# A chunked RWKV-7 kernel: packed scratch tiles moved by many small DMAs, and the state chain moved from ScalarE to VectorE

## The chip, the cores and the metric

One core of one Trainium2 chip runs the whole program. The metric is device time in microseconds (us), the median of several runs. A change of about 0.2% (4 us) can be told from none.

## The reference, cut to what matters

The input is a residual stream x of 1024 positions by 2048 channels. One combined projection feeds two groups of heads, an RWKV-7 group of 16 heads and a sliding-window attention group of 16 heads; both are gated, joined and projected back.

```python
h = rmsnorm(x, norm_gain[l])
proj = (h @ w_in[l]).astype(f32)                 # 2048 -> 6528 columns
p_rwkv, p_attn = proj[..., :RWKV_COLS], proj[..., RWKV_COLS:]
y_rwkv = rwkv7_group(p_rwkv, ...)
y_attn = swa_sink_alibi_group(p_attn, attn_sinks[l].astype(f32))
mix = jnp.concatenate([y_rwkv, y_attn], axis=-1).astype(x.dtype)
x = x + mix @ w_out[l]
return rmsnorm(x, final_gain)

# rwkv7_scan, per head, state S is 64 x 64
def step(S, inp):
    r_t, w_t, k_t, v_t, kk_t, b_t = inp
    sa = -jnp.einsum('bhvk,bhk->bhv', S, kk_t)
    S = S * w_t[:, :, None, :] + sa[..., None] * b_t[:, :, None, :] + v_t[..., None] * k_t[:, :, None, :]
    y = jnp.einsum('bhvk,bhk->bhv', S, r_t)
    return S, y
```

## The kernel before

The projections are computed in tiles of 128 output channels by 512 positions (a half of the sequence). A tile is four *quarters*. A quarter is 12 matmuls of 128x128 by 512 columns (line 1120): weights and x are split into a high and a low part, and three products are summed. The two parts of a weight come from ScalarE (`w_hi`, line 525) and from VectorE or GpSimd (`w_lo`, lines 719 and 505), four quarters ahead of TensorE; SyncE loads `w_raw` into three buffers.

Everything else is written into this stream of quarters by hand. There are 16 *intervals* of 24 quarters, one for each pair of heads in each half. `current(gq)` gives, for quarter gq, the intervals that are active and the step `at` in each. Each engine runs one loop over the quarters and does, in its own queue's order, what belongs to `at`: `channels(j, at)` prepares interval j, and `recurrence(j - 1, at)` works on the one before. All engines run their queues in order and wait on counting semaphores, so a wait holds back all that stands behind it on that engine.

The recurrence is done in 8 chunks of 64 positions. For each chunk a 64x64 unit triangular matrix I + L has to be inverted. These are the steps that matter here:

- `at` 2: SyncE stores the masked L of all 16 matrices (8 pairs of head and 128-block, 2 chunk parities) to a scratch tensor in device memory. `at` 3: it reads the 16x16 diagonal blocks back as 64 partitions of 256 elements (`sub_l`).
- `at` 4: GpSimd inverts the 64 diagonal blocks by 15 pairs of multiply and subtract (`inverses`) and makes a transposed copy. `sub_done` counts it.
- `at` 8: SyncE stores the inverses (X) and their transposes (XT). `at` 9: it fetches them into `x16` and `x16_t`, in the layout of 64x64 matrices with zeros off the diagonal blocks. `x_back` counts the fetches.
- `at` 12: TensorE waits for `x_back` and begins to join the blocks (line 1264, `from_chunks(6, masked_l, x16)`); further products follow at 14 to 18.
- `at` 19: TensorE computes the transition matrices `mt` and the chunks' own contributions; from `at` 20 on, the *state chain* takes the state through 8 chunks. Its even steps stand in the middle of a quarter (`between`), its odd ones at the start of the next quarter.
- `at` 24: outputs from the states; at 25 to 35 their normalization and gating, and the store of the result to the scratch tensor MIX (line 375).

In the scratch tensors of before each 64x64 matrix has a slot of `BLOCK_STEP` = 64 * 64 + 64 elements. With that step the 16x16 diagonal blocks of all matrices lie at one constant distance, so that two views of the same memory serve: `whole(name)` takes the full matrices and `diagonal(name)` the 64 blocks. What lies off the diagonal in X and XT is zeroed once at the start (`x_zero`, line 421).

In the state chain of before the contributions are accumulated in bank 6 of PSUM, each chunk's chain matmul adds the transition of the last state onto its 64 columns (line 1378), and ScalarE copies the sum out, scaled by `pc`, as the next state (line 525, reported under the name `states`).

VectorE's own work near the chain, in `channels`: at 20 it evicts the tile of r (line 737), at 21 it shifts it (752, 753), at 22 it multiplies it by the decay (857), at 23 it makes the bonus product s1 (861), for which TensorE waits at 24 (line 1173). At the start of the second half and of the output projection it also splits 16 pieces of x (`slices`, lines 728 and 731), four per quarter from `at` 22 of that interval on.

Of the kernel before, what the change touches and what calls it, by code (L numbers as in the profile page):

```python
# [10 lines left out]
ALU = mybir.AluOpType  # L11
# [3 lines left out]
P = 128  # L15
# [3 lines left out]
HD = 64  # L19
PAIRS = 8  # L20
# [36 lines left out]

BLOCK_STEP = C * C + C  # L60
# [61 lines left out]
def program(nc, io, scr):  # L122
    with ExitStack() as ctx:
# [68 lines left out]
        gt = pt[:, 0].rearrange("p (b c t) -> p b c t", b=NB, c=2)  # L192
        sub_l = x32[0:BH * 8, 0:4].rearrange("p f (a t) -> p (f a) t", t=SUB)
# [45 lines left out]
        x_zero = sem("x_zero")  # L239
# [8 lines left out]
        h_full, h_read = sem("h_full"), sem("h_read")  # L248
# [22 lines left out]

        def whole(name):

            return scr[name].rearrange("(m r) -> m r", r=BLOCK_STEP)[:, 0:C * C].rearrange("m (s t) -> m s t", t=C)

        def diagonal(name):

            places = scr[name].rearrange("(p r) -> p r", r=BLOCK_STEP * SUB // C)[:, 0:SUB * C]
            return places.rearrange("p (s t) -> p s t", t=C)[:, :, 0:SUB]
# [21 lines left out]
        with nc.Block() as block:  # L301
            @block.sync
            def _(sp):
# [39 lines left out]
                def recurrence(i, at):  # L343
                    if at == 2:
                        sp.wait_ge(a_read, 2 * i + 2)
                        for c in range(2):
                            sp.dma_start(whole("L")[BH * c:BH * (c + 1)].rearrange("m s t -> s m t"),
                                         am[us_rows(c), :, :, c, 1 - c].rearrange("s b h t -> s (b h) t")
                                         ).then_inc(l_out, 16)
                    if at == 3:  # L350
                        sp.wait_ge(l_out, 2 * 16 * (i + 1))
                        sp.wait_ge(lev_full, 5 * i)
                        sp.dma_start(sub_l, diagonal("L")).then_inc(l_in, 16)
                    if at == 8:
                        sp.wait_ge(sub_done, i + 1)
                        if i == 0:
                            sp.wait_ge(x_zero, 4 * 16)
                        sp.dma_start(diagonal("X"), sub_x[:, 0]).then_inc(x_out, 16)
                        sp.dma_start(diagonal("XT"), sub_x[:, 1]).then_inc(x_out, 16)
                    if at == 9:  # L360
                        sp.wait_ge(x_out, 2 * 16 * (i + 1))
# [56 lines left out]
                sp.wait_ge(pool_inited, 1)  # L418
                for c in range(2):
                    for name in ("X", "XT"):  # L420
                        sp.dma_start(whole(name)[BH * c:BH * (c + 1)].rearrange("m s t -> s m t"), x16[us_rows(c)]
                                     ).then_inc(x_zero, 16)
# [27 lines left out]
            def _(pool):  # L450
# [7 lines left out]
                def inverses(i):  # L458
                    pool.wait_ge(l_in, 16 * (i + 1))
                    pool.wait_ge(x_out, 2 * 16 * i)  # L460
# [35 lines left out]
                nc.gpsimd.memset(x16[:], 0.0)  # L496
                nc.gpsimd.memset(state[:], 0.0)
# [25 lines left out]
            def _(act):  # L523
# [131 lines left out]
                def chain(i, m):  # L655

                    act.wait_ge(state_full, NCH * i + m + 1)
                    dst = states[:, m + 1] if m < NCH - 1 else state[:, i % PAIRS]
                    copy(dst, psum[:, 6, m * HD:(m + 1) * HD], pc[:, i % 2, m:m + 1]).then_inc(state_new, 1)

# [21 lines left out]
                for gq in range(QUARTERS):  # L682
                    for j, at in current(gq):
                        if j >= 1 and 21 <= at < 25:
# [779 lines left out]
```

## Time and profile before

| | |
|---|---|
| median of 3 runs | 2005.89 us (2005.13 to 2006.47) |
| the profiled execution's own time | 2006.47 us |
| its span, first to last instruction | 2004.7 us |
| mean granted TensorE clock | 0.992 of full |
| busy: TensorE, its weight loads | 97%, 77% of the span |
| busy: VectorE, ScalarE, GpSimd | 61%, 40%, 18% |
| DMA packets | 208454, of them 114960 under 512 bytes |

The profile names each instruction by its line in the kernel; SPq is SyncE's queue, DVE VectorE, ACT ScalarE, POOL GpSimd, PE TensorE and PEld its weight loads. Where a line is that of a helper, the name of the tile tells the use.

### The profile page before, as it was taken

Reading aid. Unit: us, or ns where it says so; the run is one execution under the profiler, and the core shown is the slowest. Engines: PE = TensorE matmul, PEld = TensorE weight load, DVE = VectorE, ACT = ScalarE, POOL = GpSimd, SP = SyncE. Lnnn points to the kernel's source line nnn. Section 1 sums busy time; section 2 is a strip of 40 time slices with the busy share of each in tenths; the row PEclk is TensorE's granted clock in tenths of the full one; section 3 lists DMA queues with packets and bytes.
Section 4 is the critical chain, followed back from the end, with each engine's and each line's share of the span. In section 5 each row is a group of like instructions: output and inputs, shape, how many; then the busy total and the mean of one; then the engine's idle time right before and its main releaser. Section 6 shows DMA issues by size and latency. Waiting matters only on the chain.

```text
span 2004.7 us, 39462 instructions
## 1 busy us (share of the span) xinstructions
PE 1945.7 (97%) x15982; PEld 1542.9 (77%) x15982; DVE 1231.6 (61%) x2272; ACT 801.1 (40%) x1566; POOL 364.7 (18%) x671
## 2 busy tenths in 40 slices
PE   8999999999999999999999999999999999999994
PEld 5777777778787877777787787878777778887883
DVE  5657575767667576665757676675757664336434
ACT  6443434343434254434343434343434443234220
POOL 0001213031312121012131303121212132111112
PEclk9999999999999999999999999999999999999997
DMA  5533232332323234332323233232323443456542
GB/s 180 175 98 88 71 98 72 94 79 86 90 80 95 75 90 147 99 87 72 98 72 93 73 92 90 79 95 75 90 75 90 154 109 101 123 164 203 157 120 105
DMA packets 208454, 207.25 MB, mean 103 GB/s; under 512 B 114960, under 2 KB 117008, under 8 KB 208272
## 3 DMA queue, kind: packets, MB, share of 16 engines
q1 hardware_dynamic: 208272, 204.73, 36.7%
q8 instruction: 126, 2.06, 0.4%
q14 instruction: 56, 0.46, 0.1%
HBM read 181.08 MB, written 23.59 MB: 102 GB/s over the span
## 4 chain that ended last, share of the span: by engine, by line
PE 89%; DVE 5%; ACT 3%; DMA 2%; issue 1%; DVEq 0%; POOL 0%; SPq 0%; ACTq 0%; POOLq 0%
PE psum L1120 68%; PE psum L1105 3%; PE psum L1273 2%; PE psum L1228 2%; PE psum L1254 2%; PE psum L1189 2%; ACT score L599 2%; PE psum L1264 1%; ACT w_hi L525 1%; PE psum L1378 1%; DVE score L919 1%; PE psum L1340 1%; PE psum L1212 1%; PE psum L1144 1%; DVE w_lo L719 1%; PE psum L1173 1%
## 5 line engine op out<-in xcount | busy, mean ns | idle before, releaser
L1120 PE MATMUL psum<-x_hi,w_hi 128*128 128x512 f32 x2144 | 892.4, 416 | 9.9 <-DVE x_lo L728 7.6
L1120 PE MATMUL psum<-x_hi,w_lo 128*128 128x512 f32 x2144 | 840.3, 392 | 0.0
L1120 PE MATMUL psum<-x_lo,w_hi 128*128 128x512 f32 x2144 | 837.8, 391 | 0.0
L525 ACT ACTIVATE w_hi<-w_raw 128x512 fp32r<-128x512 f32 x536 | 335.1, 628 | 873.3 <-PE psum L1120 864.8
L719 DVE TENSOR_TENSOR w_lo<-w_raw,w_hi 128x512 fp32r<-128x512 f32 x456 | 318.4, 699 | 558.2 <-ACT w_hi L525 543.9
L1120 PEld LDWEIGHTS psum<-x_hi,w_hi 128*128 128x128 f32 x2144 | 403.7, 188 | 129.2 <-issue 30.8
L1120 PEld LDWEIGHTS psum<-x_hi,w_lo 128*128 128x128 f32 x2144 | 403.4, 188 | 89.2
L1120 PEld LDWEIGHTS psum<-x_lo,w_hi 128*128 128x128 f32 x2144 | 404.5, 189 | 78.4 <-issue 8.0
L505 POOL TENSOR_TENSOR w_lo<-w_raw,w_hi 128x512 fp32r<-128x512 f32 x80 | 103.8, 1298 | 504.0 <-ACT w_hi L525 504.0
L462 POOL COPY xt<-sub_ident 64x256 f32<-64x256 f32 x16 | 7.9, 495 | 483.9 <-DMA x<-scratch_L 483.9
L470 POOL TENSOR_TENSOR xt<-xt,x 64x15 f32<-64x15 f32 (+7 forms) x240 | 88.0, 367 | 18.8
L489 POOL TENSOR_TENSOR v<-v,kb 128x512 f32<-128x512 f32 x30 | 39.5, 1317 | 283.1 <-ACT kb L666 283.1
L468 POOL TENSOR_TENSOR x<-x,xt 64x15 f32<-64x15 f32 (+7 forms) x240 | 82.2, 343 | 18.8
L525 ACT ACTIVATE states<-psum,pc 128x64 f32<-128x64 f32 x112 | 35.2, 315 | 107.0 <-PE psum L1378 106.9
L737 DVE TENSOR_TENSOR raw<-psum,rms 128x512 f32<-128x512 f32 x68 | 46.7, 687 | 33.9 <-PE psum L1120 31.5
L476 POOL MEMSET score<- 64x512 f32 x16 | 8.4, 527 | 307.3 <-PE psum L1105 307.1
L599 ACT ACTIVATE score<-score,top 128x256 f32<-128x256 f32 x128 | 63.1, 494 | 0.0
L525 ACT ACTIVATE late<-psum 64x256 f32<-64x256 f32 (+2 forms) x128 | 58.4, 482 | 1.1
L1378 PEld LDWEIGHTS psum<-states,score 128*128 128x128 f32 x256 | 48.5, 190 | 11.1 <-ACT states L525 0.6
L752 DVE TENSOR_TENSOR work<-raw 128x512 f32<-128x512 f32 x48 | 47.7, 994 | 4.5
L956 DVE TENSOR_TENSOR score<-cst,psum 64x256 f32<-64x256 f32 x64 | 26.8, 419 | 37.8 <-PE psum L1332 37.1
L896 DVE SCALAR_TENSOR_TENSOR score<-cst,psum 128x256 f32<-128x256 f32 x128 | 45.1, 415 | 3.5 <-DVE ym L1039 3.4
(238 smaller groups left out, 2019.6 us busy)
## 6 DMA issues: line engine op xcount, KB each, us to landing
w_raw<-in_w_in SPq DMA_DIRECT2D x408, 256.0 KB, 2.7
w_raw<-in_w_out SPq DMA_DIRECT2D x128, 256.0 KB, 2.7
stage<-in_x_t SPq DMA_DIRECT2D x20, 256.0 KB, 3.6
stage<-scratch_MIX SPq DMA_DIRECT2D x19, 256.0 KB, 3.9
scratch_L<-late SPq DMA_DIRECT2D x32, 128.0 KB, 2.6
x<-scratch_X SPq DMA_DIRECT2D x32, 128.0 KB, 3.4
x_t<-scratch_XT SPq DMA_DIRECT2D x32, 128.0 KB, 3.7
scratch_MIX<-sa SPq DMA_DIRECT2D x16, 256.0 KB, 3.1
```

The costliest lines, as they stand in the source:

```text
L468: then(nc.gpsimd.tensor_tensor(t, left, right, ALU.mult))
L470: then(nc.gpsimd.tensor_tensor(rows, rows, t, ALU.subtract))
L505: nc.gpsimd.tensor_tensor(w_lo[x % SPLIT][:], w_raw[x % RAW][:], w_hi[x % SPLIT][:].bitcast(F32), ALU.subtract).then_inc(w_ready_pool, 1)
L525: return nc.scalar.activation(dst, src, ACT.Copy, scale=scale)
L599: nc.scalar.activation(score[:, x], score[:, x], ACT.Exp, bias=top[:, 1, x:x + 1], accum_out=top[:, 2, x:x + 1])
L719: nc.vector.tensor_tensor(w_lo[gq % SPLIT][:], w_raw[gq % RAW][:], w_hi[gq % SPLIT][:].bitcast(F32), ALU.subtract).then_inc(w_ready, 1)
L737: then(nc.vector.tensor_tensor(dst, psum[:, s % 2], rms[s // H1][:], ALU.mult))
L752: then(nc.vector.tensor_tensor(dst, raw[:, 0:HALF], raw[:, 1:HALF + 1], ALU.subtract))
L896: ins = nc.vector.scalar_tensor_tensor(score[:, 2 * bb + hh], dist, -slope, psum[:, 6 + hh, bb * 2 * BT:(bb + 1) * 2 * BT], ALU.mult, ALU.add)
L1105: return nc.tensor.transpose(dst, src, const("ident"))
L1120: mm = nc.tensor.matmul(psum[:, s % 2], wt[gq % SPLIT][:, cols], xx[:, c], start=(c == 0 and wt is w_hi and xx is x_hi), stop=(c == KC - 1 ...
L1378: nc.tensor.matmul(psum[:, 6, m * HD:(m + 1) * HD], mt[:, m], states[:, m], start=False, stop=True, skip_group_check=True).then_inc(state_ ...
```

## The change

Two things are changed together.

The scratch tensors L and X become packed: only the 16x16 diagonal blocks are stored, each block of 16 positions (f = 0 to 7, in partitions 16f to 16f + 15) by its own DMA. L is stored by 8 DMAs instead of 2. X and its transpose go out in one DMA from `sub_x`, and come back by 24: for each f one into x16 and two into x16_t. The zeroing at the start goes; instead `x16_t` is cleared in its own memory by GpSimd, as `x16` was already.

In the state chain the contributions are no longer accumulated with the transition. VectorE multiplies them all by `pc` in one operation into a new tile `fresh` (at 19, between the making of `mt` and of `gt`). Each chain matmul writes columns 0 to 63 of bank 7 alone, and VectorE, not ScalarE, makes the next state as `psum * pc + fresh` in one operation. Its steps stand in VectorE's order ahead of `channels` at 20 to 24, the odd step of a quarter first and then the even one.

```diff
@@ SyncE: recurrence @@
                     if at == 2:
                         sp.wait_ge(a_read, 2 * i + 2)
-                        for c in range(2):
-                            sp.dma_start(whole("L")[BH * c:BH * (c + 1)].rearrange("m s t -> s m t"),
-                                         am[us_rows(c), :, :, c, 1 - c].rearrange("s b h t -> s (b h) t")
+                        for f in range(P // SUB):
+                            c = 1 if f < 4 else 0
+                            rows = slice(f * SUB, (f + 1) * SUB)
+                            cols = slice((f % 4) * SUB, (f % 4 + 1) * SUB)
+                            sp.dma_start(scr["L"][f].rearrange("m s t -> s m t"),
+                                         am[rows, :, :, c, 1 - c, cols].rearrange("s b h t -> s (b h) t")
                                          ).then_inc(l_out, 16)
                     if at == 3:
-                        sp.wait_ge(l_out, 2 * 16 * (i + 1))
+                        sp.wait_ge(l_out, 8 * 16 * (i + 1))
                         sp.wait_ge(lev_full, 5 * i)
-                        sp.dma_start(sub_l, diagonal("L")).then_inc(l_in, 16)
+                        sp.dma_start(sub_l, scr["L"].rearrange("f m s t -> (f m) s t")).then_inc(l_in, 16)
                     if at == 8:
                         sp.wait_ge(sub_done, i + 1)
-                        sp.dma_start(diagonal("X"), sub_x[:, 0]).then_inc(x_out, 16)
-                        sp.dma_start(diagonal("XT"), sub_x[:, 1]).then_inc(x_out, 16)
+                        sp.dma_start(scr["X"].rearrange("f m x s t -> (f m) x s t"), sub_x).then_inc(x_out, 16)
                     if at == 9:
-                        for c in range(2):
-                            sp.dma_start(x16[us_rows(c)], whole("X")[BH * c:BH * (c + 1)].rearrange("m s t -> s m t")
+                        for f in range(P // SUB):
+                            rows = slice(f * SUB, (f + 1) * SUB)
+                            cols = slice((f % 4) * SUB, (f % 4 + 1) * SUB)
+                            sp.dma_start(x16[rows, :, cols], scr["X"][f, :, 0].rearrange("m s t -> s m t")
                                          ).then_inc(x_back, 16)
-                        for hh in range(2):
-                            sp.dma_start(x16_t[head_rows(hh)], whole("XT")[hh::2].rearrange("m s t -> s m t")
-                                         ).then_inc(x_back, 16)
+                            c = 1 if f < 4 else 0
+                            for hh in range(2):
+                                rows = slice(hh * HD + (f % 4) * SUB, hh * HD + (f % 4 + 1) * SUB)
+                                sp.dma_start(x16_t[rows, NB * c:NB * (c + 1), cols],
+                                             scr["X"][f, hh::2, 1].rearrange("b s t -> s b t")).then_inc(x_back, 16)
@@ VectorE: transition, and the chain taken over from ScalarE @@
                     dve.sem_inc(mt_ready, 1)
+                    dve.wait_ge(n_full, i + 1)
+                    then(nc.vector.tensor_tensor(fresh, psum[:, 6].rearrange("p (m d) -> p m d", d=HD),
+                                                 pc[:, j].unsqueeze(2).broadcast_to([P, NCH, HD]), ALU.mult))
+                    dve.sem_inc(fresh_ready, 1)
...
+                def chain(i, m):
+                    n = i % PAIRS
+                    dve.wait_ge(state_full, NCH * i + m + 1)
+                    dst = states[:, m + 1] if m < NCH - 1 else state[:, n]
+                    then(nc.vector.scalar_tensor_tensor(dst, psum[:, 7, 0:HD], pc[:, i % 2, m:m + 1], fresh[:, m],
+                                                        ALU.mult, ALU.add))
+                    dve.sem_inc(state_new, 1)
@@ TensorE: the chain @@
                     if m == 0:
                         pe.wait_ge(mt_ready, i + 1)
+                        pe.wait_ge(h_read, i + 1)
+                        pe.wait_ge(fresh_ready, i + 1)
                     else:
                         pe.wait_ge(state_new, NCH * i + m)
-                    nc.tensor.matmul(psum[:, 6, m * HD:(m + 1) * HD], mt[:, m], states[:, m], start=False, stop=True,
-                                     skip_group_check=True).then_inc(state_full, 1)
+                    nc.tensor.matmul(psum[:, 7, 0:HD], mt[:, m], states[:, m], start=True, stop=True
+                                     ).then_inc(state_full, 1)
```

## Rows read from the trace of the kernel before

**Rows 1.** Page, part 4: the chain that ended last, by engine.
```profile
PE 89%; DVE 5%; ACT 3%; DMA 2%; issue 1%; DVEq 0%; POOL 0%; SPq 0%; ACTq 0%; POOLq 0%
```

**Rows 2.** Waits of TensorE: line <- releaser, total us, times, longest us.
```profile
PE psum L1105 <- DVEq L921: 9.4, 16, 1.6
PE psum L1173 <- DVEq L862: 8.6, 3, 4.0
```

**Rows 3.** Timeline of SyncE, two intervals: start us, us, line, what, issues merged.
```profile
161.56 0.59 SPq L358 DMA_DIRECT2D scratch_X<-xt  x1
...
938.42 1.27 SPq L347 DMA_DIRECT2D scratch_L<-late  x2
939.74 0.63 SPq L310 DMA_DIRECT2D w_raw<-in_w_in  x1
941.69 0.59 SPq L353 DMA_DIRECT2D x<-scratch_L  x1
...
961.27 0.58 SPq L358 DMA_DIRECT2D scratch_X<-xt  x1
...
964.54 1.74 SPq L363 DMA_DIRECT2D x<-scratch_X  x2
966.33 1.30 SPq L366 DMA_DIRECT2D x_t<-scratch_XT  x2
```

**Rows 4.** Timeline of TensorE, the same intervals: first use of x16.
```profile
178.15 0.69 PE L1264 MATMUL psum<-x,late 64*64 64x64 f32 x32
...
975.42 0.69 PE L1264 MATMUL psum<-x,late 64*64 64x64 f32 x32
```

**Rows 5.** Timeline of GpSimd: first and last instruction of one interval's inverses.
```profile
946.15 0.39 POOL L462 COPY xt<-sub_ident 64x256 f32<-64x256 f32 x1 [20.57 <-DMA x<-scratch_L]
...
960.19 1.01 POOL L471 COPY xt<-xt 64x256 f32<-64x256 f32 x1
```

**Rows 6.** Weight loads by line: duration of the issue in ns, least/median/most.
```profile
L310 SPq DMA_DIRECT2D w_raw<-in_w_in x408: 327/328/1527, 1.2 to 1559.9; - x136
```

**Rows 7.** Timeline of SyncE at the start: small loads back to back.
```profile
26.29 0.42 SPq L411 DMA_DIRECT2D par<-in_par  x1
26.76 0.42 SPq L412 DMA_DIRECT2D sinks<-in_sinks  x1
```

**Rows 8.** DMA issues: KB each, median us from issue to landing.
```profile
par<-in_par SPq DMA_DIRECT2D x1, 8.5 KB, 1.7
sinks<-in_sinks SPq DMA_DIRECT2D x1, 8.0 KB, 2.8
```

**Rows 9.** Stretches: us, busy (x) of PE, PEld, DVE, ACT, POOL; clock; DMA, GB/s.
```profile
795.00:800.00 5.00, 3.73 (x7) 2.31 (x8) 4.24 (x7) 3.13 (x5) 0.00 (x0) 0.53 0.84 259
800.00:805.00 5.00, 5.00 (x19) 4.00 (x18) 3.89 (x9) 2.01 (x4) 0.00 (x0) 0.79 0.51 164
```

**Rows 10.** Timeline of TensorE: the matmul after the longest wait for line 862.
```profile
796.27 2.07 PE L1173 MATMUL psum<-work,cst 128*128 128x512 f32 x2 [4.05 <-DVEq L862]
```

**Rows 11.** Groups by line and shape: busy us, mean ns of one, idle before.
```profile
L752 DVE TENSOR_TENSOR work<-raw 128x512 f32<-128x512 f32 x48 | 47.7, 994 | 4.5
L881 DVE TENSOR_TENSOR late<-psum,cst 128x512 f32<-128x512 f32 x64 | 41.2, 686 | 5.6 <-PE psum L1189 3.2
L525 ACT ACTIVATE states<-psum,pc 128x64 f32<-128x64 f32 x112 | 35.2, 315 | 107.0 <-PE psum L1378 106.9
L939 DVE TENSOR_TENSOR x<-x,psum 128x256 f32<-128x256 f32 x32 | 12.0, 418 | 4.2 <-PE psum L1273 4.2
L997 DVE COPY states<-state 128x64 f32<-128x64 f32 x16 | 3.1, 195 | 2.3
```

**Rows 12.** Timeline of TensorE: two consecutive steps of the state chain.
```profile
916.61 0.33 PE L1378 MATMUL psum<-states,score 128*128 128x64 f32 x2
918.21 0.33 PE L1378 MATMUL psum<-states,score 128*128 128x64 f32 x2
```

**Rows 13.** Timeline of VectorE: its idle time behind the product s1.
```profile
927.45 0.69 DVE L719 TENSOR_TENSOR w_lo<-w_raw,w_hi 128x512 fp32r<-128x512 f32 x1 [7.72 <-ACT w_hi L525]
```

More of the change, by code:

```diff
@@ L192, in program @@
         gt = pt[:, 0].rearrange("p (b c t) -> p b c t", b=NB, c=2)
+        fresh = pt[:, 1].rearrange("p (m d) -> p m d", d=HD)
         sub_l = x32[0:BH * 8, 0:4].rearrange("p f (a t) -> p (f a) t", t=SUB)
@@ L270, in p @@
             return par[:, n, at:at + 1]
[L272 to L279, printed above, removed]
         def pool_low(gq):
@@ L417, in _ @@
                 load_up(1)
[L418 to L422, printed above, removed]
                 for gq in range(QUARTERS):
@@ L459, in inverses @@
                     pool.wait_ge(l_in, 16 * (i + 1))
-                    pool.wait_ge(x_out, 2 * 16 * i)
+                    pool.wait_ge(x_out, 16 * i)
                     pool.wait_ge(u_full, 2 * i)
@@ L496, in _ @@
                 nc.gpsimd.memset(x16[:], 0.0)
+                nc.gpsimd.memset(x16_t[:], 0.0)
                 nc.gpsimd.memset(state[:], 0.0)
@@ L653, in recurrence @@
                                              ).then_inc(y_root, 1)
[L655 to L659, printed above, removed]
                 def square(u):
@@ L682, in _ @@
                 for gq in range(QUARTERS):
-                    for j, at in current(gq):
-                        if j >= 1 and 21 <= at < 25:
-                            chain(j - 1, 2 * (at - 21) + 1)
                     if gq + 4 < QUARTERS:
                         high(gq + 4)
-                    for j, at in current(gq):
-                        if j >= 1 and 20 <= at < 24:
-                            chain(j - 1, 2 * (at - 20))
                     cg = chunk_group(gq)
@@ L950, in transition @@
                 def transition(i):
+                    j = i % 2
                     dve.wait_ge(mg_full, i + 1)
@@ L1006, in recurrence @@
                         transition(i)
+                    if 21 <= at < 25:
+                        chain(i, 2 * (at - 21) + 1)
+                    if 20 <= at < 24:
+                        chain(i, 2 * (at - 20))
                     if at == 24:
@@ L1178, in products @@
                         pe.wait_ge(rkr_ready, i + 1)
-                        pe.wait_ge(h_read, i)
+                        pe.wait_ge(fresh_ready, i)
                         pe.wait_ge(state_new, NCH * i)
@@ L1298, in recurrence @@
                         pe.wait_ge(s_read, 2 * i + 2)
-                        pe.wait_ge(x_back, 4 * 16 * (i + 1))
+                        pe.wait_ge(x_back, 24 * 16 * (i + 1))
                         from_chunks(6, masked_l, lambda b, c, hh: x16[us_rows(c), 2 * b + hh]).then_inc(lev_full, 1)
@@ L1341, in recurrence @@
                                                           kbt[:, b, c, rows], uv[:, c, b, hh],
-                                                          start=(b == 0 and c == 0), stop=False,
-                                                          skip_group_check=True)
+                                                          start=True, stop=True, skip_group_check=True)
+                        mm.then_inc(n_full, 1)
                         for b in range(NB):
@@ L1408 @@
     "MIX": (KC, P, T),
-    "L": (2 * BH * BLOCK_STEP,), "X": (2 * BH * BLOCK_STEP,), "XT": (2 * BH * BLOCK_STEP,),
+    "L": (P // SUB, BH, SUB, SUB), "X": (P // SUB, BH, 2, SUB, SUB),
 }
```

9 lines of the change are left out of this document (3 added, 6 removed).

## The prediction

> **What bounds the kernel now.** The chain that ended last is read first: 89% of it is TensorE [rows 1]. So only what makes TensorE wait, or run slower, changes the time. The waits of TensorE come next: one in each of the 16 intervals, in front of a turn of the softmax scores (9.4 us together, 1.6 the longest), and three in front of line 1173 (8.6 us together) [rows 2]. Neither the scratch exchange nor the state chain stands among these. The question is how far off these two are, and the timelines of SyncE, GpSimd and TensorE tell that for one interval.
>
> In the interval that stores L at 938.42, two issues store it, and the next (which waits for both) goes out at 941.69. GpSimd starts its inverses at 946.15 and ends them at 961.20; SyncE stores X and XT at 961.27, starts to fetch them back at 964.54, and issues the last of four fetches by 967.63 [rows 3, 5]. TensorE first reads x16 at 975.42, 14.15 us after the store at 961.27 [rows 3, 4]. In the first interval the same distance is 178.15 - 161.56 = 16.6 us [rows 3, 4]. I use their mean, 15.4 us, for all 16.
>
> **The change, part by part.**
>
> *Small stores of L.* Two issues become eight. What one costs SyncE is the disputed price. From below: two back-to-back loads of plain two-level shape went out 0.47 us apart [rows 7]. A lone weight load takes 0.33 us [rows 6], the floor if issues in a row cost no more than lone ones. From above: two three-level issues took 1.27 to 1.30 us, 0.65 each, and a plain weight load right behind such a pair also took 0.63 [rows 3]. A lone three-level store with 1024 pieces took 0.58 us [rows 3], much the same as its neighbours with 512. So it seems to be the three-level shape that costs, not the number of pieces, and the new issues (16 rows of 8 or 4 blocks of 64 bytes) have that shape. I take 0.60 us from start to start, nearer the upper end. The last store then starts 7 x 0.60 = 4.2 us after the first instead of 0.64: +3.6. From there to line 353 stays as it is, 941.69 - 939.06 = 2.6 us. The read of sub_l, now 64 packed runs of 1 KB, replaces one that took 4.46 us from issue to GpSimd's start [rows 3, 5]; small loads landed in 1.7 and 2.8 us [rows 8], so I take 1.0 us off, bounds 0.4 to 1.5. GpSimd starts and ends 2.6 us later. Nothing covers this: SyncE issued the store of X 0.07 us after GpSimd ended [rows 3, 5].
>
> *Packed store of X and 24 fetches.* One store instead of two saves the second's issue: 2.6 us instead of 3.27 until fetching starts. Then 24 issues: the last starts 23 x 0.60 = 13.8 us later and lands in 2.3 us, between the 1.7 and 2.8 of the small loads [rows 8]. From the old time of the store, x_back is full at 2.6 + 2.6 + 13.8 + 2.3 = 21.3 us. TensorE wants it at 15.4: a wait of 5.9 us per interval, 94 us over 16.
>
> Bounds: at 0.47 us an issue, with landings of 1.7, it is 1.7 + 2.6 + 10.8 + 1.7 = 16.8, a wait of 1.4 us (22 us in all). At 0.65 with 2.8, and only 0.4 saved in each of the two places, 3.5 + 2.9 + 15.0 + 2.8 = 24.2, a wait of 8.8 (141 us). At 0.33 it is 0.7 + 2.6 + 7.6 + 1.7 = 12.6: hidden.
>
> The Trainium skill, page "DMA: Bandwidth & Descriptors", section "Issuing engines are not separate DMA queues", holds that the sequencer's time to initiate a DMA is usually small relative to the DMA itself. By that rule the number of issues would hardly matter and the kernel would stay at 2006 us. Here 24 issues at 0.60 us against a landing of about 2.3 us speak against it.
>
> *What is queued behind the fetches.* The next weight load and the store of the previous mix (line 375) stand behind them in SyncE's queue. A weight fetched after the last issue lands, is split by ScalarE and then VectorE, and VectorE normalizes the second softmax round only after that. I put this at some 6 us after the last issue. TensorE, released by x_back 2.3 us after the last issue, has some 1.3 us of small matmuls (0.69 of them at 975.42 [rows 4]) and a quarter of about 2.7 us (two of the 1.60 us steps [rows 12] without their chain matmuls) to run before it wants that softmax. The two meet within half a microsecond, and I add nothing. If the load lands a microsecond late, it is 16 us more.
>
> *The clock.* After TensorE had waited 4.05 us in front of line 1173 [rows 10], its granted clock fell to its 1.2 GHz level: 0.53 and 0.79 of full in the two stretches of 5 us from 795 us on, 5 x 0.47 + 5 x 0.21 = 3.4 us of work lost, 0.4 of it while it was idle anyway [rows 9]. The waits forecast here are longer than that. I take 2.5 us for each (bounds: nothing, and 3.0), 40 us over 16. The Trainium skill, page "TensorE: Matmul & The Clock Gate", section "Part 1: The HAM clock gate", says that the throttled state is the default and activity releases it; the trace agrees, at 0.53.
>
> *The state chain.* ScalarE's eight copies of 315 ns per interval go, and VectorE gets eight operations from PSUM (between a 128x64 copy at 195 ns and a 128x256 operation at 418; I take 250) and one full-width multiply of 0.69 us [rows 11]. Matmuls stay the same in number and size. The multiply lies in front of the chain's first step, a quarter (2.7 us) ahead of need. The round trip was PE, ScalarE 0.32, PE within the 1.60 us between two steps [rows 11, 12]; VectorE is no slower by itself. What is new is order: the shift of r, its product with decay and the product s1 now stand between chain steps on a queue that waits for TensorE in mid quarter. VectorE was idle for 7.72 us behind them, from 919.73 to 927.45 [rows 13]; that idle time is the cover. The worst place is the third step behind the shift: 1.0 us on average, twice that beside GpSimd's weight split, plus 0.75 us, against the two steps (3.2 us) until TensorE wants the result. It fits; s1, which line 1173 waits for, now ends in the last microsecond before it is wanted. Cost in an ordinary interval: 0, bound 0.5 (8 us in all).
>
> Twice, where a new half or w_out begins, four x_lo splits stand ahead of a chain step on VectorE; there TensorE waits already (two of the three waits in front of line 1173, up to 4.05 us [rows 2]). Some of the new wait replaces the old one. I take 2 us each, 4 us in all, bounds 0 and 8.
>
> *The rest at nothing.* The four zeroing DMAs at the start go: TensorE does not wait for weights there. The memset of x16_t runs on GpSimd while it is idle. ScalarE's freed 2.5 us per interval was idle time of an engine that waits for TensorE.
>
> **Sum.** The profiled execution took 2006.5 us (span 2004.7; the median of the runs is 0.6 below it): 2006.5 + 94 + 40 + 4 = 2144.5 us, so 2144.
>
> **Rivals.**
> 1. *Issues are cheaper, some 0.45 to 0.52 us.* For it: the pair 0.47 us apart, also small loads [rows 7]. Against: shape. Waits of 0.5 to 3.5 us, 8 to 56 us in all, with the clock falling seldom: 2015 to 2075 us.
> 2. *The exchange stays hidden.* Below 0.42 us an issue x_back is in time: 2006 us, with the chain at most 2010. For it: only the lone load at 0.33 [rows 6].
> 3. *Faster.* With the exchange hidden, GpSimd's inverses start later and no longer run beside the first softmax round on VectorE, and the wait before the turned scores (9.4 us in all [rows 2]) goes: 1997 us. It decides below 0.42 us an issue and if that overlap is what makes the wait; nothing shows the latter.
> 4. *Worse.* Issues at 0.65 or more, the weight and mix transfers behind them late too, the clock down after each wait: 2006 + 141 + 48 + 16 = 2211 us.
> 5. *VectorE's chain becomes the bound.* If each step comes one VectorE operation late, 7 steps x 0.7 x 16 = 78 us without any wait for x_back: 2084. Against it: 7.72 us of idle cover [rows 13].
>
> **How the numbers follow.** My forecast (wait of 4 to 8 us per interval, clock falls; 2075 to 2195 us) gets 0.53, rival 1 gets 0.24, rival 2 0.09, rival 3 0.03, rival 4 0.08, rival 5 0.03. The range from 2020 to 2195 leaves out rivals 2, 3, 4 and the bottom of rival 1. A measurement of this kernel tells a change of 0.2% (4 us). Slower 0.88, same 0.09, faster 0.03.
>
> **What would show it.** In the changed profile: per interval eight stores, one read, one store, 24 fetches on SyncE, with 0.60 us from start to start; GpSimd's inverses 2.6 us later; TensorE waiting some 6 us before the first from_chunks of x16 (line 1264 before), released by a DMA into x_t, in each of 16 intervals; the granted clock falling behind each such wait, its mean from 0.992 to about 0.96; no wait of TensorE in the chain outside the two places named. The prediction is wrong if the issues go out 0.45 us apart or less, if the clock stays up, or if TensorE waits in the chain at VectorE in every interval.

## The result

| | before | after |
|---|---|---|
| median | 2006.1 us (4 runs) | 2065.11 us (4 runs, 2063.19 to 2066.71) |
| span of the profiled execution | 2004.7 us | 2056.1 us |
| mean granted TensorE clock | 0.992 | 0.988 |
| TensorE idle in the span (span less busy) | 59.0 us | 97.1 us |

The changed kernel is slower by 59 us, a ratio of 1.0294 with an interval from 1.0276 to 1.0312. The forecast had the sign and the place, and more than twice the size: +138 us. What happened is rival 1 (issues of 0.45 to 0.52 us, 2015 to 2075 us), to which I had given 0.24.

The profiled execution of after took 2057.9 us, 7 below its median, so the sums below explain 51.4 us of span: 38.1 of them are more idle time of TensorE, 13.3 are more busy time. The 7 us go with the clock: the profiled execution was granted 0.988, the four of the median 0.982 to 0.986. A difference of 0.003 over 2060 us is 6 us, an estimate from these figures.

The page of after, parts 1 and 4: totals, and the chain that ended last by engine.

```profile
PE 1959.0 (95%) x15982; PEld 1549.3 (75%) x15982; DVE 1251.0 (61%) x2416; ACT 767.4 (37%) x1438; POOL 369.9 (18%) x672
...
PE 54%; DVE 11%; SPq 11%; POOL 10%; DMA 8%; issue 4%; ACT 2%; DVEq 0%; ACTq 0%; POOLq 0%
```

In [rows 1] the chain was TensorE at 89% and SyncE at 0%. Now SyncE, DMA and GpSimd, the three stations of the scratch exchange, hold 29% of it. The number of matmuls is the same.

Waits of TensorE in after: line <- releaser, total us, times, longest us.

```profile
PE psum L1257 <- DMA x_t<-scratch_X: 22.9, 16, 2.4
PE psum L1098 <- DVEq L897: 16.1, 27, 1.6
PE psum L1373 <- DVEq L955: 12.1, 4, 3.3
...
PE psum L1266 <- DVEq L924: 2.4, 10, 0.3
...
PE psum L1166 <- DVEq L838: 0.9, 1, 0.9
```

Line 1257 is 1264 of before, 1098 is 1105, 1166 is 1173. Against [rows 2]: the wait for the last fetch of X is new, in each of 16 intervals, 1.43 us on average; the wait for a softmax round grew from 9.4 to 16.1; the wait in front of 1166 fell from 8.6 to 0.9, but four waits in the chain (1373) took its place. With some small ones these account for the 38 us of idle time.

SyncE in one interval of after, to be laid beside [rows 3]: start us, us, line, what, issues merged.

```profile
963.09 3.66 SPq L337 DMA_DIRECT2D scratch_L<-late  x8
...
967.90 0.46 SPq L343 DMA_DIRECT2D x<-scratch_L  x1
...
985.95 0.46 SPq L346 DMA_DIRECT2D scratch_X<-xt  x1
986.45 0.58 SPq L297 DMA_DIRECT2D w_raw<-in_w_in  x1
...
988.58 1.98 SPq L358 DMA_DIRECT2D x_t<-scratch_X  x2
990.60 0.42 SPq L353 DMA_DIRECT2D x<-scratch_X  x1
991.07 0.90 SPq L358 DMA_DIRECT2D x_t<-scratch_X  x2
992.01 0.43 SPq L353 DMA_DIRECT2D x<-scratch_X  x1
...
999.53 0.91 SPq L358 DMA_DIRECT2D x_t<-scratch_X  x2
1000.48 0.90 SPq L297 DMA_DIRECT2D w_raw<-in_w_in  x2
```

A group of three fetches takes 992.01 - 990.60 = 1.41 us, 0.47 per issue, and the eight stores go out at the same pace. That is the lower bound, not the 0.60 I took. 15 of the 16 rows of 24 fetches also hold one longer gap (here 1.98 instead of 0.90).

GpSimd and TensorE in the same interval, to be laid beside [rows 4, 5]; the bracket is the idle time before the instruction and its releaser.

```profile
970.82 0.39 POOL L449 COPY xt<-sub_ident 64x256 f32<-64x256 f32 x1 [20.88 <-DMA x<-scratch_L]
...
984.86 1.01 POOL L458 COPY xt<-xt 64x256 f32<-64x256 f32 x1
```

```profile
1001.75 0.69 PE L1257 MATMUL psum<-x,late 64*64 64x64 f32 x32 [1.59 <-DMA x_t<-scratch_X]
...
1006.12 1.09 PE L1098 MATMUL psum<-cst,score 128*128 128x128 f32 x8 [0.33 <-DVEq L897]
```

TensorE is released 1001.75 - 1000.0 = 1.75 us after the last fetch went out, which agrees with the median landing of these fetches:

```profile
x_t<-scratch_X SPq DMA_DIRECT2D x256, 4.0 KB, 1.6
```

And 4.4 us later it waits once more, 0.33 us, for the softmax whose weight load stood behind the fetches (issued at 1000.48).

Taken over all 16 intervals, worked out from the timelines of these three engines (mean us after the first store of L; the last two columns are experiments told below):

```
                              before  after   L undone  exchange, L wide
read of L issued                3.29   4.85    3.30      3.29
GpSimd starts the inverses      6.78   7.91    6.50      6.56
its last copy starts           20.33  22.02   19.77     19.89
store of X                     21.50  22.84   20.95     20.96
first fetch                    24.92  25.21   23.61     23.54
last pair of fetches starts    26.28  36.26   34.82     34.83
TensorE first uses x16         36.76  38.52   37.25     37.21
```

### The profile page after: what moved, and what is told of

Its sections match the earlier page's. It is cut to its first block, busy times and chain, and to the rows that moved or that the text cites. A ratio compares the mean times of both kernels' runs of the same rounds, so it can differ in the third digit from the quotient of the medians.

```text
span 2056.1 us, 40076 instructions
## 1 busy us (share of the span) xinstructions
PE 1959.0 (95%) x15982; PEld 1549.3 (75%) x15982; DVE 1251.0 (61%) x2416; ACT 767.4 (37%) x1438; POOL 369.9 (18%) x672
## 4 chain that ended last, share of the span: by engine, by line
PE 54%; DVE 11%; SPq 11%; POOL 10%; DMA 8%; issue 4%; ACT 2%; DVEq 0%; ACTq 0%; POOLq 0%
PE psum L1113 43%; SPq L358 6%; POOL xt L457 4%; POOL x L455 4%; SPq L353 3%; DMA x<-scratch_L 2%; SPq L337 2%; PE psum L1266 2%; DVE w_lo L695 2%; DMA w_raw<-in_w_in 2%; DMA scratch_X<-xt 2%; DMA scratch_L<-late 1%; ACT w_hi L513 1%; PE psum L1373 1%; DVE late L857 1%
## 5 line engine op out<-in xcount | busy, mean ns | idle before, releaser
L493 POOL TENSOR_TENSOR w_lo<-w_raw,w_hi 128x512 fp32r<-128x512 f32 x80 | 102.8, 1286 | 510.3 <-ACT w_hi L513 510.3
L953 DVE SCALAR_TENSOR_TENSOR states<-psum,pc,pt 128x64 f32<-128x64 f32 x112 | 31.7, 283 | 117.4 <-PE psum L1373 116.9
L457 POOL TENSOR_TENSOR xt<-xt,x 64x15 f32<-64x15 f32 (+7 forms) x240 | 92.5, 386 | 18.8
L455 POOL TENSOR_TENSOR x<-x,xt 64x15 f32<-64x15 f32 (+7 forms) x240 | 88.5, 369 | 18.8
L1373 PEld LDWEIGHTS psum<-states,score 128*128 128x128 f32 x256 | 49.3, 194 | 24.4 <-DVEq L955 13.8
L1373 PE MATMUL psum<-states,score 128*128 128x64 f32 x256 | 43.9, 253 | 12.1 <-DVEq L955 12.1
L1098 PE MATMUL psum<-cst,score 128*128 128x128 f32 x256 | 34.7, 279 | 16.1 <-DVEq L897 16.1
L1098 PEld LDWEIGHTS psum<-cst,score 128*128 128x128 f32 x256 | 27.7, 141 | 28.5 <-DVEq L897 27.9
```

Of the source, the lines that this page charges most:

```text
L455: then(nc.gpsimd.tensor_tensor(t, left, right, ALU.mult))
L457: then(nc.gpsimd.tensor_tensor(rows, rows, t, ALU.subtract))
L493: nc.gpsimd.tensor_tensor(w_lo[x % SPLIT][:], w_raw[x % RAW][:], w_hi[x % SPLIT][:].bitcast(F32), ALU.subtract).then_inc(w_ready_pool, 1)
L1098: return nc.tensor.transpose(dst, src, const("ident"))
L1373: nc.tensor.matmul(psum[:, 7, 0:HD], mt[:, m], states[:, m], start=True, stop=True).then_inc(state_full, 1)
```

## The experiments

### The two parts of the change, each alone

The first kernel has the packed exchange of after with the chain of before on ScalarE.

```diff
 # before, with these from after: 8 stores of L, one read, one store of X, 24 fetches
-                        for c in range(2):
-                            sp.dma_start(x16[us_rows(c)], whole("X")[...]).then_inc(x_back, 16)
+                        for f in range(P // SUB):
+                            sp.dma_start(x16[rows, :, cols], scr["X"][f, :, 0]...).then_inc(x_back, 16)
+                            ...
```

> The kernel before with the packed exchange alone (8 stores of L, one of X, 24 fetches); the state chain stays on ScalarE. Theory: the late x_back and what it drags behind it make most of the change, 2 to 2.4 us in each of 16 intervals: 2038 to 2045 us. Rival: the exchange costs only TensorE's wait for x_back seen in the profile (23 us): 2029 us, and the chain makes the rest.

Measured: 2050.65 us, ratio 1.022 (1.0204 to 1.0235), +44 us, above the range expected. Its waits of TensorE:

```profile
PE psum L1254 <- DMA x_t<-scratch_X: 24.1, 16, 3.4
PE psum L1095 <- DVEq L911: 16.6, 28, 1.6
```

These two are those of after to about a microsecond; the wait for s1 stayed (9.1 us, 8.6 in before). The exchange is most of the loss.

The second kernel has the chain of after and the exchange of before.

```diff
 # before, with the chain of after
-                    # ScalarE: next state = copy of psum[:, 6, m], scaled by pc
+                    # VectorE: next state = psum[:, 7, 0:HD] * pc + fresh[:, m]
```

> The kernel before with the state chain on VectorE alone; the exchange stays as before. Theory: it costs only at the two places where splits of x stand ahead of a chain step, some 6 to 9 us each after the old wait in front of line 1173 is taken off: 2018 to 2024 us. Rival: VectorE's chain delays each interval by half a microsecond or more: over 2028 us.

Measured: 2012.35 us, ratio 1.0036 (1.0023 to 1.0049), +6 us, below the range expected. The wait for s1 fell from 8.6 to 0.9 us and four waits in the chain, 11.8 us (3.4 the longest), came instead: most of the price was paid already, as the forecast had argued for these two places. The medians add up to 44.4 + 6.1 = 50.6 us (rounded), and both together cost 59.0. By the three intervals the 8.4 us between lie somewhere from 3 to 14. In the profiled executions nothing is left over: 2053.16 - 2006.47 = 46.7 and 2011.69 - 2006.47 = 5.2 make 51.9, against 51.4. The traces thus show no interaction of the two parts; what the median has more stayed open.

### Where the chain waits

VectorE of after at the start of the second half, 805 to 817 us:

```profile
805.30 1.84 DVE L704 SCALAR_TENSOR_TENSOR x_lo<-stage,par,x_hi 128x512 fp32r<-128x512 f32 x2 [0.94 <-ACT x_hi L513]
807.07 1.40 DVE L704 SCALAR_TENSOR_TENSOR x_lo<-work,par,x_hi 128x512 fp32r<-128x512 f32 x2
808.39 0.27 DVE L953 SCALAR_TENSOR_TENSOR states<-psum,pc,pt 128x64 f32<-128x64 f32 x1
...
813.55 2.52 DVE L704 SCALAR_TENSOR_TENSOR x_lo<-stage,par,x_hi 128x512 fp32r<-128x512 f32 x3 [2.96 <-ACT x_hi L513]
```

and TensorE, with the clock of the stretch behind the first wait:

```profile
808.78 0.66 PE L1373 MATMUL psum<-states,score 128*128 128x64 f32 x2 [3.34 <-DVEq L955]
...
817.04 0.43 PE L1373 MATMUL psum<-states,score 128*128 128x64 f32 x2 [3.21 <-DVEq L955]
```

```profile
805.00:810.00 5.00, 1.66 (x6) 1.15 (x6) 3.74 (x7) 2.14 (x4) 0.94 (x1) 0.88 0.80 248
```

A chain step of 0.27 us stands behind four splits that themselves wait for ScalarE's x_hi, 2.96 us before 813.55. If that order is the cause, putting the steps ahead of the splits takes the waits away:

```diff
                     if gq + 4 < QUARTERS and not pool_low(gq + 4):
                         low(gq + 4)
+                    for j, at in current(gq):
+                        if j >= 1 and 21 <= at < 25:
+                            chain(j - 1, 2 * (at - 21) + 1)
+                        if j >= 1 and 20 <= at < 24:
+                            chain(j - 1, 2 * (at - 20))
                     cg = chunk_group(gq)
                     if cg:
                         slices(*cg)
```

> The changed kernel with the chain steps taken ahead of the four x_lo splits in VectorE's order. Theory: the two waits of 3.2 to 3.3 us at the start of the second half, the two of 3.2 and 2.4 us before the output projection and their clock falls go, and a smaller wait in front of line 1166 comes back: 2050 to 2056 us. Rival: the splits end just as much later and TensorE waits for x_lo or for line 838 instead: 2063 to 2067 us.

Measured: 2052.44 us, ratio to before 1.023 (1.0209 to 1.025), 12.7 us less than after. The waits in the chain:

```profile
PE psum L1167 <- DVEq L838: 3.8, 3, 2.8
...
PE psum L1374 <- DVEq L955: 3.3, 2, 2.1
```

12.1 us became 3.3; the wait for s1 came partly back (0.9 to 3.8). The order behind the splits is the cause of most of the chain's waits. What that is worth is less sure: by the intervals 7 to 18 us, and the spans of the two profiled executions differ by 2.9 only, as the wait for X was longer in this one (26.6 us).

### Which of the 24 fetches is late, and what stands behind them

TensorE's first product needs only x16, a third of the fetches. Here these eight go first, on a semaphore of their own, and the 16 into x16_t are waited for two quarters later:

```diff
                         for f in range(P // SUB):
                             sp.dma_start(x16[rows, :, cols], ...).then_inc(x_back, 16)
+                        for f in range(P // SUB):
                             for hh in range(2):
-                                sp.dma_start(x16_t[...], ...).then_inc(x_back, 16)
+                                sp.dma_start(x16_t[...], ...).then_inc(xt_back, 16)
@@ TensorE @@
                     if at == 12:
-                        pe.wait_ge(x_back, 24 * 16 * (i + 1))
+                        pe.wait_ge(x_back, 8 * 16 * (i + 1))
                     if at == 14:
+                        pe.wait_ge(xt_back, 16 * 16 * (i + 1))
```

> The changed kernel with the same 24 fetches, but the 8 into x16 first and counted by a semaphore of their own; the 16 into x16_t are waited for only two quarters later, where they are first read. Theory: TensorE's wait for x_back (1.6 us per interval) goes, but the weight load and the mix store stand behind 24 issues as before, so the second softmax round stays late: between 2035 and 2048 us. Rival: all the delay was the wait for x_back: 2028 us. Rival 2: the queue behind the fetches sets the time and nothing is gained: 2065 us.

Measured: 2070.40 us, ratio 1.0324 (1.0304 to 1.0343): 5 us slower than after. The range expected is missed, and rival 2 (nothing is gained) comes nearest. The wait for X is gone from the list, and this took its place:

```profile
PE psum L1101 <- DVEq L900: 46.9, 32, 3.6
```

The chain of causes can be read in one interval, through SyncE, ScalarE, VectorE and TensorE:

```profile
992.99 3.64 SPq L354 DMA_DIRECT2D x<-scratch_X  x8
996.67 7.46 SPq L361 DMA_DIRECT2D x_t<-scratch_X  x16
1004.18 0.90 SPq L298 DMA_DIRECT2D w_raw<-in_w_in  x2
...
1006.93 0.63 ACT L516 ACTIVATE w_hi<-w_raw 128x512 fp32r<-128x512 f32 x1 [5.78 <-DMA w_raw<-in_w_in]
...
1007.59 0.69 DVE L698 TENSOR_TENSOR w_lo<-w_raw,w_hi 128x512 fp32r<-128x512 f32 x1 [4.93 <-ACT w_hi L516]
...
1009.86 1.48 PE L1101 MATMUL psum<-cst,score 128*128 128x128 f32 x8 [3.57 <-DVEq L900]
```

The weight load goes out at 1004.18, when the last of 24 issues is through; ScalarE stands idle 5.78 us for it, VectorE 4.93 for ScalarE, and TensorE 3.57 for the softmax behind them on VectorE. One long wait also costs clock. The stretch behind it:

```profile
1010.00:1015.00 5.00, 5.00 (x20) 4.13 (x19) 4.56 (x8) 1.08 (x2) 1.04 (x2) 0.66 0.28 79
```

5 x 0.34 = 1.7 us lost there; the mean clock of this kernel is 0.984.

So the load has to pass the fetches. In the next kernel the next weight load stands between the eight and the sixteen:

```diff
 # on top of x16 first
+                        load_w(base(i + 1) + at + 7)
                         for f in range(P // SUB):
                             for hh in range(2):
                                 sp.dma_start(x16_t[...], ...).then_inc(xt_back, 16)
```

> The kernel with the x16 fetches first (the run before this one) and, besides, the next weight load issued between those 8 fetches and the 16 into x16_t. Theory: what the 24 issues cost is the head of SyncE's queue: the weight behind them is late for ScalarE's and VectorE's split and so for the second softmax round. With both out of the way TensorE's waits of 3.6 us in front of the turned scores go, and the time falls by 35 to 45 us against that run: 2022 to 2035 us. Rival: the wait comes from the exchange itself (L late, or contention): the time stays above 2055 us.

Measured: 2037.35 us, ratio 1.017 (1.0145 to 1.0194), 33 us less than with the load behind, though 2 above the range expected. With x16 in time, one DMA's place in the queue is worth that much. Two waits of TensorE, and one of VectorE:

```profile
PE psum L1275 <- DVEq L933: 12.7, 13, 1.6
PE psum L1107 <- DVEq L906: 12.5, 16, 1.6
```

```profile
DVE ym L922 <- DMA scratch_MIX<-ym: 21.7, 14, 2.0
```

The softmax wait fell from 46.9 to 12.5 us, near the 9.4 of [rows 2]. The third thing in the queue shows now: the store of the previous mix from `ym`, still behind the sixteen. VectorE waits for it before it writes `ym` again (never in before or after), its evictions come later, and TensorE waits 12.7 us for them at line 1275, against 2.4 in after. Where the 12.7 us come from is read from these rows; no run moved the store alone.

Does the load alone do it, with the fetches in after's order and one x_back?

```diff
                         for f in range(P // SUB):
+                            if f == 3:
+                                load_w(base(i + 1) + at + 7)
```

> The changed kernel in its own order of fetches, with the next weight load issued after the first nine of the 24. Theory: x_back stays late, by one more issue (0.47 us, 7 us in all), and the small wait behind it for the softmax goes (some 0.3 us per interval): 2062 to 2070 us, no gain without the other half. Rival: the weight alone set the time: 2030 us.

Measured: 2062.74 us, ratio 1.0278 (1.0258 to 1.0298): no gain over after. The softmax wait went down to 12.0, and the wait for the fetches up to 31.2 (16 times, 3.4 the longest).

The two limits stand within half a microsecond of each other: in after the softmax waits behind that for X are 0.33 us in the interval shown and (16.1 - 9.4) / 16 = 0.4 on average. Taking away the wait for X alone makes it 5 us slower, the late load alone gives 2 us, which is within the noise, and both together give 28 us (2065.11 - 2037.35).

### The eight stores of L

After, with L stored by two issues and read as before. In this kernel the inverted blocks come back to other places than they came from, so that its output differs; the work is the same.

```diff
-                        for f in range(P // SUB):
-                            sp.dma_start(scr["L"][f]..., am[rows, :, :, c, 1 - c, cols]...).then_inc(l_out, 16)
+                        for c in range(2):
+                            sp.dma_start(whole("L")[BH * c:BH * (c + 1)]..., am[us_rows(c), :, :, c, 1 - c]...)
-                        sp.dma_start(sub_l, scr["L"]...)
+                        sp.dma_start(sub_l, diagonal("L"))
```

> The changed kernel with L stored and read as before (2 wide stores, one strided read); X stays packed with 24 fetches. Theory: GpSimd's inverses start and end about 1.5 us earlier, and since nothing covers that, the wait for x_back of 1.4 us per interval goes and with it most of the exchange's cost: 2038 to 2048 us. Rival: the 24 fetches alone set the time and the stores of L are covered: 2063 us or more.

Measured: 2031.81 us, ratio 1.0129 (1.0114 to 1.0144), 33 us less than after, more than expected.

```profile
PE psum L1106 <- DVEq L905: 11.2, 25, 1.6
...
PE psum L1265 <- DMA x_t<-scratch_X: 6.8, 6, 1.5
```

The wait for the fetches fell from 22.9 to 6.8 us, that for the softmax from 16.1 to 11.2. The clock rose too, to 0.990 in the middle of its executions from 0.985 in after's. The same was done with the chain of before, and with X's places put right (the packed X ordered matrix first), so that it compares with the exchange alone:

```diff
 # the exchange alone, with L by 2 issues, and
-                        sp.dma_start(scr["X"].rearrange("f m x s t -> (f m) x s t"), sub_x)
+                        sp.dma_start(scr["X"].rearrange("m f x s t -> (m f) x s t"), sub_x)
```

> The kernel before with the packed X and its 24 fetches, but L in 2 wide stores and the chain on ScalarE. Theory: the stores of L make most of the exchange's 44 us, since nothing covers them on the way to the inverses: 2012 to 2022 us. Rival: the fetches make it: over 2030 us.

Measured: 2023.00 us, ratio 1.0077 (1.0061 to 1.0092), 1 above the range expected. Of the exchange's 44 us the small stores of L, with their packed read, make 28; the other 17 are the store of X and its 24 fetches. These shares hold only beside each other: the next experiment has eight stores of L too (wider ones), with 8 fetches in place of 24, and stays within 2 us of before. What counts is the sum against the time until TensorE needs x16.

### Shape or number of pieces

My price rested on a choice: I held that three-level shape costs and the number of pieces does not. Here both kinds of DMA keep three levels and are cut into fewer pieces. L goes out by 8 issues of 16 rows x 8 (128 pieces of 256 bytes), X and XT come back by 8 issues of 32 rows x 8 (256 pieces), all else as before.

```diff
-                        for c in range(2):
-                            sp.dma_start(whole("L")[BH * c:BH * (c + 1)]..., am[us_rows(c), :, :, c, 1 - c]...)
+                        for f in range(P // SUB):
+                            sp.dma_start(whole("L")[BH * c:BH * (c + 1), at_s]..., am[rows, :, :, c, 1 - c]...)
```

> The kernel before with its 256-byte pieces and its three-level views, but L stored by 8 issues of 16 rows (128 pieces each) and X and XT fetched by 8 issues of 32 rows (256 pieces each). If an issue's price hangs on the number of pieces, the stores of L go out 0.47 us apart and the fetches between 0.47 and 0.64; if on the shape, both at 0.64. The time should stay near 2006 us either way, 8 fetches at 0.64 adding some 2.6 us to an exchange that has about 5 us to spare.

Measured: 2007.46 us (one run). SyncE in one interval:

```profile
937.79 3.68 SPq L350 DMA_DIRECT2D scratch_L<-late  x8
...
965.93 1.81 SPq L368 DMA_DIRECT2D x<-scratch_X  x4
967.78 1.94 SPq L373 DMA_DIRECT2D x_t<-scratch_XT  x4
```

Eight in 3.68 us are 0.47 each, with 128 pieces. The last four, with 256, take 1.94, 0.49 each. With 512 it was 0.65 [rows 3]. All are of three levels, so the shape theory falls. The number of bytes fell together with that of the pieces here, but it is not what counts: weight loads of 256 KB in 128 pieces go out 0.47 us apart too (the pair at 1000.48 in after). So in these rows what rises above 0.47 goes with the number of pieces.

Part of the price falls on the issue that comes next. The same weight load took 0.63 us right behind a store of 512 pieces [rows 3] and 0.43 right behind the eight small stores (966.79 in after); I had read the 0.63 as a price of its own. And pieces are not the whole rule: right behind the packed store of X, 64 pieces of 2 KB, it took 0.58 (986.45 in after).

### All undone but the 24 fetches

After, with L by two issues, x16 first, the weight load between, and the chain steps ahead of the splits. The 24 fetches and VectorE's chain stay.

```diff
 # after + L by 2 issues + x16 first + load between + chain first
```

> The changed kernel, still with 24 fetches and VectorE's chain, but with every place at which it was seen to lose time put right: L in 2 wide stores, the x16 fetches first, the next weight load between the fetches, the chain steps ahead of the x_lo splits. Theory: the issues themselves cost nothing when nothing urgent stands behind them: 2006 to 2013 us. Rival: the 24 issues, or VectorE's chain, have a cost of their own: over 2018 us.

Measured: 2011.72 us, ratio 1.0027 (1.0018 to 1.0036), 53 us less than after. Its waits:

```profile
PE psum L1394 <- DVEq L974: 4.6, 2, 2.5
PE psum L1286 <- DVEq L943: 4.6, 5, 1.7
```

No DMA of the exchange stands among them, and the softmax wait is 8.7 us, below that of before. What is new against before is 4.6 in the chain and 4.6 behind the mix's store (1286 is 1275 of the kernel with the load between). The 24 fetches and VectorE's chain together cost 5 us over the whole kernel, as long as nothing that is needed soon queues behind them. That is a net figure: chain and s1 together wait 6.0 us here (4.6 and 1.4), less than the 8.6 of s1 in before. What the 24 fetches cost by themselves in this order, no run shows.

### A version that beats both

The chain's waits showed what the splits of x do in before too: s1 waits behind them ([rows 2], 8.6 us). Before, with the splits behind the interval's work:

```diff
                     cg = chunk_group(gq)
-                    if cg:
-                        slices(*cg)
                     for j, at in current(gq):
                         if j >= 1:
                             recurrence(j - 1, at)
                         if j < INTERVALS:
                             channels(j, at)
+                    if cg:
+                        slices(*cg)
```

> The kernel before, with the x_lo splits of a new phase behind the recurrence and the channels in VectorE's order, so that line 1173 no longer waits for them. Theory: the waits of 4.05 and 3.62 us and the two clock falls (3.0 and 1.7 us of lost work) shrink: 1996 to 2003 us. Rival: TensorE meets the same splits one quarter later as a wait for x_lo: 2005 to 2007 us.

Measured: 2000.94 us, ratio 0.9974 (0.9963 to 0.9986), 5 us faster than before.

```profile
PE psum L1120 <- DVE x_lo L728: 11.9, 3, 7.4
...
PE psum L1173 <- DVEq L862: 0.9, 1, 0.9
```

8.6 us became 0.9, and 4.3 of the gain went back, as TensorE now waits for the splits themselves (7.6 to 11.9). The difference is small, a quarter of a percent, but clear of the noise.

## Why the prediction was wrong

By its own steps:

*What bounds the kernel; the place of the loss.* Right: the new wait lies before the first use of x16, released by a DMA into x_t, in each of 16 intervals.

*Price of an issue.* Wrong, and this is the step that failed: 0.60 us taken, 0.47 measured. I had both numbers, [rows 3] and [rows 7], and reasoned from one row (1024 pieces in 0.58) that shape counts and pieces do not. That row was the first of a pair, with nothing just ahead of it. Its neighbour behind it, SyncE of before, took 0.67:

```profile
961.90 0.67 SPq L359 DMA_DIRECT2D scratch_XT<-xt  x1
```

So twice the pieces cost a little more than the 0.65 of 512, not less. And a DMA with 1024 pieces is no witness for one with 64 or 128. Between a row of 512 pieces and a row of plain loads, the new issues were nearer to the latter.

*Small stores of L.* The last store was forecast 3.6 us later, GpSimd's start 2.6. At 0.47 the last store is 7 x 0.47 - 0.64 = 2.65 later, and GpSimd started 1.1 later (7.91 - 6.78). The price of the issue is one part of this; the other is that I let the time from the last store to the read stand as it was, at 2.6 us. It shrank to 967.90 - (963.09 + 7 x 0.47) = 1.5. A smaller store lands sooner: by the median, stores of L of 128 KB landed in 2.6 us (before), of 32 KB in 1.8 (the kernel of fewer pieces), of 8 KB in 1.5 (after). The read took 0.4 us off, the lower bound, not 1.0. GpSimd's last copy then started 1.7 us later (22.02 - 20.33), more than its first; that was in no step. As this copy was also shorter (0.74 against 0.93 us on average), the store of X went out 1.3 later.

*The wait for x_back.* Forecast 21.3 us from the old time of the store, made of 2.6 + 2.6 + 13.8 + 2.3. Measured, means of 16: 1.3 + 2.4 + 11.5 + 1.8 = 17.0, against 15.3 until need. Of the error of 4.3 us the row of issues makes 2.3, the stores of L with all behind them 1.3, the landing 0.5. The wait was 1.43 us, 22.9 in all, against 5.9 and 94. The lower bound given (1.4 us, 22 in all) was hit. Its two prices were nearly the true ones, but its terms were 1.7 + 2.6 + 10.8 + 1.7, and that their errors cancel (the longer gap in the row against the earlier store) is luck.

The Trainium skill, page "DMA: Bandwidth & Descriptors", section "Issuing engines are not separate DMA queues", holds that the time to initiate a DMA is usually small relative to the DMA itself. This trace bears it out for a weight load (0.33 us beside a landing of 2.7) and not for these: 0.47 us beside a landing of 1.6, and 24 of them take 11.5, seven landings.

*What is queued behind the fetches.* I wrote that load and x_back meet within half a microsecond, and added nothing. They do meet: the second wait in the interval shown is 0.33 us, and the softmax waits grew by 6.7 us over 16 intervals. What I missed is what it means for a cure. The load behind the row of issues is a second limit of the same size: with the first gone, the softmax wait is 46.9 us, 37 more than before. The store of the mix, which rival 4 had late too, is a third.

*The clock.* Forecast 40 us, with a fall behind each of 16 waits of 6 us. The mean fell from 0.992 to 0.988, some 8 us. Behind 12 of the 16 waits for X, of 0.3 to 1.8 us, the granted clock stayed at 1.00; it fell behind the four longest, of 2.0 to 2.4 us. Two stretches of after, behind a wait of 1.59 and one of 2.02 us:

```profile
1001.00:1006.00 5.00, 4.04 (x48) 3.15 (x48) 2.08 (x7) 0.75 (x2) 0.00 (x0) 1.00 0.70 220
...
1196.00:1201.00 5.00, 4.25 (x44) 3.53 (x45) 2.06 (x7) 0.63 (x1) 0.00 (x0) 0.70 0.75 231
```

It also fell behind three of the four waits in the chain and one for the softmax. The length of a wait does not settle it alone: with x16 first, a wait of 3.64 us at 281.8 was followed by a clock of 1.00. The forecast wait was too long, so this term was too.

*The chain.* Ordinary intervals: no wait, right. The two places where halves change: right in place and mechanism. Forecast 4 us, bound 8. Alone it cost 6, in the bound. In the combination, putting the steps ahead gained 12.7 in the medians (7 to 18), more than the 4 forecast. I had counted the splits' own time and not that they stand waiting for ScalarE (0.94 and 2.96 us).

*The sum.* With the wait and the clock as measured and the chain as forecast, the same sum gives 2006.5 + 23 + 8 + 4 = 2041.5 against 2058 profiled and 2065 in the median. Of the 16 us up to 2058, 6.7 are softmax waits and some 4 small ones; about 5 are busy time that the mean clock does not account for, and stayed open. The 7 us to the median go with the lower clock of its executions.

## What to carry to other kernels

Price a row of DMA issues by rows whose requests have a similar number of pieces, and when two rows disagree, ask which of them the new one resembles in that. Then look at what stands behind the row in the same queue: a load that is needed soon can be a second limit hidden behind the first, and one of them taken away alone shows no gain. A short step on an in-order engine inherits every wait ahead of it, so it goes ahead of work that waits for others.

## What the runs showed of the hardware

*Issue time on SyncE by pieces.* Start to start in a row: 0.47 us with 64 to 128 pieces of 64 bytes, with 128 of 256 bytes and with 128 of 2 KB, 0.49 with 256 pieces, 0.65 with 512. Smaller requests did not go below 0.47 in a row; a weight load with nothing just ahead took 0.33. The 24 issues are not quite evenly spaced: 15 of 16 rows in after hold one gap longer by 0.6 to 1.2 us, at no fixed place. Its cause is open.

*GpSimd beside VectorE.* The same GpSimd operation took 0.65 or 0.27 us. Rows of GpSimd in after, one line and one shape (64x55):

```profile
973.86 0.65 POOL L455 TENSOR_TENSOR x<-x,xt 64x55 f32<-64x55 f32 x1
...
980.32 0.27 POOL L455 TENSOR_TENSOR x<-x,xt 64x55 f32<-64x55 f32 x1
```

and VectorE at those times:

```profile
973.68 0.69 DVE L695 TENSOR_TENSOR w_lo<-w_raw,w_hi 128x512 fp32r<-128x512 f32 x1 [3.96 <-ACT w_hi L513]
...
979.64 1.21 DVE L880 TENSOR_REDUCE top<-score 128x4 f32<-128x1024 f32 x1
```

The long one falls beside an operation with two tensor inputs, the short one beside a reduction with one. The length of the inverses changed with where they fell: from first to last copy 13.3 us on average when they start 6.5 us after the store of L, 13.6 at 6.8 (before), 14.1 at 7.9. A first copy 1.1 us late became a last copy 1.7 us late. The Trainium skill, page "SBUF — State Buffer", section "SBUF: two separate sides", states that a VectorE operation with two inputs in SBUF and a GpSimd operation that reads SBUF exclude each other for the length of an instruction. The trace agrees in these rows; no run here moved only the overlap, so for the 1.7 us it is an inference.
